# A decoder step on one core: the first root after the first condition group, and nine early weight slots at other places among the condition slots

## The chip, the cores and the metric

One core of a Trainium2 chip runs the whole kernel in one launch. The metric is the device time in microseconds (us) of one execution, as the median of several. What separates two versions in a measurement of this kernel is about 0.2% of it.

## What is computed

One step of a single-layer decoder for a prompt of 256 tokens and 8 samples of 4 tokens, 288 columns in all, with a model width of 2048. All data and weights are 32-bit floats. The stretch that the change touches is the start of the layer:

```python
ada = jnp.dot(jax.nn.silu(c), p["w_ada"]) + p["b_ada"]
sh1, sc1, gt1, sh2, sc2, gt2 = jnp.split(ada[:, None, :], 6, axis=-1)
h = _rmsnorm(x, p["g_norm1"]) * (1.0 + sc1) + sh1
... = _split_cols(jnp.dot(h, p["w_in"]))
```

`h` feeds every input projection and the two gates `sigmoid(gate_gdn)` and `sigmoid(gate_dsa)` of the merge. Behind this come the gated DeltaNet branch, the sparse attention branch, the merge, the output projection and the feed-forward part, whose weights are most of the 380 MB that the kernel reads.

## The kernel before, in words

Weights come from memory in slots of 512 KB: 4 tiles of 128 input rows by 256 output columns. SP's queue issues their loads in one fixed order; for the first stage that order is the list `FIRST`, made by `first_loads` (line 91). TensorE (PE), VectorE (DVE), ScalarE (ACT) and GpSimd (POOL) each run their own instruction list in program order and meet by semaphores.

**Condition slots.** The first stage computes shift and scale (`w_ada`, its first 4096 columns) in 16 groups `n` of four slots `s_`; condition slot 4n+s_ is number 0 to 63. `cond` (L2402) multiplies a slot straight from its raw buffer against `c_f`, 10 columns wide, 4 matmuls a slot (the trace counts two passes for each, so x8), and frees the buffer. There are 8 raw buffers: SP loads slot j+8 when PE has finished slot j. After the first slot of group n+1, `turn(n)` (L2444) transposes the result of group n; around it DVE copies (`cond_copy`, L1489) and adds the bias (`cond_bias`, L1496), which gives `ada`, and for odd n also `amul`. Two groups, 2m and 2m+1, finish the shift and scale of two tiles of `h`.

**The root.** ACT squares `x` (`square_quad`, L958), DVE adds tiles (`add_squares`, L1507), PE sums over partitions (`first_sum`, L2524), ACT takes the root as Ln and Exp (`rms(0)`, L951 and L953), and DVE multiplies `x` by it (`scale_x`, L1514). Then ACT writes `h` twice per tile, rounded and full (`round_pair`, L966 and L967), and DVE takes the rest (`lo_pair`, L1520). The samples' columns go by `samples` (L1530, L1532), `round_samples` (L973) and `lo_samples` (L1538).

**Early slots.** To give PE dense work in this stage, 12 slots of the gate weights are multiplied early: early slot e = 0 to 11 belongs to output group e mod 3 and needs tiles 4(e//3) to 4(e//3)+3 of `h`. For a slot ACT rounds the weights (`hi`, L934), POOL takes the rest (`lo`, L869), and PE runs `slot`: 16 matmuls with the rounded weights (L2462, L2463) and 8 with the rest (L2467), 288 columns each. Early slots have three buffers `raw_e`: the load of slot e waits until PE has done slot e-3. `EARLY_AT` says ahead of which condition slot each stands on PE and so, with a lead of `LEAD` = 4 places, in `FIRST`:

```python
for e in range(E_IN):
    p = run.index(("early", e))
    run.insert(max(0, p - LEAD), run.pop(p))
```

Behind condition slot 63, `FIRST` goes on with early slot 9, six key pages (`gather_k`), input slots 0 to 5, early slot 10, two index pages, early slot 11, the second part of the constants and eight more index pages. After the early slots PE goes on with the input projection, slots `in`.

Of the kernel before, what the change touches and what calls it, by code (L numbers as in the profile page):

```python
# [82 lines left out]

N_EARLY = 3
EARLY = [(e % N_EARLY, e // N_EARLY) for e in range(N_EARLY * (KT // KS))]
EARLY_AT = {(7, 0): (0,), (8, 0): (1,), (9, 0): (2,), (10, 0): (3,), (11, 0): (4,), (12, 0): (5,), (14, 0): (6,), (15, 4): (7, 8)}
E_IN = N_EARLY * (KT // KS - 1)
LEAD, RAW_E = 4, 3

# [215 lines left out]
def decoder_step(nc, A, O):  # L305
# [4 lines left out]
    with ctx:  # L310
# [248 lines left out]
        const_in, out_done = sem("const_in"), sem("out_done")  # L559
# [347 lines left out]
        def _(act):  # L907
# [11 lines left out]
            def hi(name, j, i=0, per=0):  # L919

                r, use = raw_at(name, j, i, per)
                q, cnt = split_at(name, j, i, per)
                act.wait_ge((early_in if name == "early" else raw_in)[r], use * 16 + 16)

                act.wait_ge(ring_free, cnt + freed(name, j))
                if (name, j) == ("go", 3):
                    last = max(k for k in range(NFILL) if raw_at("mix", k)[0] == 5)
                    act.wait_ge(raw_free[5], raw_at("mix", last)[1] + 2)
                if small(name, j):
                    A_(raw[r][:, :, P + H:P + H + IH], raw[r][:, :, P + 64:P + 64 + IH], ACT.Copy)  # L930
                    act.drain()
                    A_(w_hi[q][:, :, SMALL], raw[r][:, :, SMALL], ACT.Copy).then_inc(hi_ready, 1)
                    return
                A_(w_hi[q], raw_of(name, r), ACT.Copy).then_inc(hi_ready, 1)  # L934
# [25 lines left out]
            def round_pair(m):  # L960

                act.wait_ge(h_t, m + 1)
                act.wait_ge(xr_ready, m // 2 + 1)
                act.wait_ge(h_lo_ready, 2 * m + 2)
                for k in (2 * m, 2 * m + 1):
                    A_(h_hi[:, k, 0:SEQ], x[:, k, 0:SEQ], ACT.Identity, scale=amul[:, k, 0:1], bias=ada[:, k, 0:1])  # L966
                    last = A_(hf[:, k % HB, :], x[:, k, 0:SEQ], ACT.Identity, scale=amul[:, k, 0:1], bias=ada[:, k, 0:1])  # L967
                last.then_inc(h_hi_ready, 2)
# [28 lines left out]
            def early_gates():  # L997

                act.wait_ge(X["o"], UNITS)
                for g in range(N_EARLY):  # L1000
                    for c in range(CT):
                        last = A_(pd[:, CT * g + c, :], park[CT * g + c], ACT.Sigmoid)
                    last.then_inc(g_sig, 1)

            for q in range(4):
                square_quad(q)
            act.wait_ge(const_in, 48)
            rms(0)
            round_pair(0)
            round_pair(1)  # L1010
            round_samples(0)
            hi("early", 0)
            round_pair(2)
            hi("early", 1)
            hi("early", 2)
            round_pair(3)
            round_samples(1)
            hi("early", 3)
            round_pair(4)
            hi("early", 4)  # L1020
            hi("early", 5)
            round_pair(5)
            round_samples(2)
            hi("early", 6)
            round_pair(6)
            for e in (7, 8, 9):
                hi("early", e)
            round_pair(7)
            round_samples(3)
            hi("early", 10)  # L1030
# [448 lines left out]
        def _(dve):  # L1479
# [31 lines left out]
            def scale_x(q):  # L1511

                xq = x[:, 4 * q:4 * q + 4, :]
                T_(xq, xq, bank[7][:, 0:N].unsqueeze(1).to_broadcast([P, 4, N]), ALU.mult).then_inc(xr_ready, 1)  # L1514
# [30 lines left out]
            for n in range(2 * KT // CT):  # L1545
                if n >= 1:
                    cond_copy(n - 1)
                    if n == 1:
                        dve.wait_ge(const_in, 48)
                    cond_bias(n - 1)  # L1550
                if n in (2, 3):
                    add_squares(2 * n - 4)
                    add_squares(2 * n - 3)
                if n in (4, 5):
                    if n == 4:
                        dve.wait_ge(rs_ready, 1)
                    scale_x(2 * n - 8)
                    scale_x(2 * n - 7)
                if n == 5 or n in (8, 12):
                    samples(n // 4 - 1)  # L1560
                if n == 5:
                    lo_pair(0)
                if n == 6:
                    lo_pair(1)
                    lo_samples(0)
                if n >= 7 and n % 2:
                    lo_pair((n - 3) // 2)
                if n in (9, 13):
                    lo_samples((n - 5) // 4)
            cond_copy(2 * KT // CT - 1)  # L1570
            cond_bias(2 * KT // CT - 1)
            samples(3)
# [817 lines left out]
        def _(pe):  # L2390
# [148 lines left out]
            for n in range(2 * KT // CT):  # L2539
                for s_ in range(KT // KS):  # L2540
                    for e in EARLY_AT.get((n, s_), ()):
                        early(e)
                    cond(n, s_)
                    if s_ == 0 and n >= 1:
                        if n == 1:
                            pe.wait_ge(const_in, 48)
                        turn(n - 1)
                    if s_ == 3 and n in (2, 3):
                        first_sum(2 * n - 4)
                        first_sum(2 * n - 3)  # L2550
            early(E_IN - 2)
            turn(2 * KT // CT - 1)
            for e in range(E_IN - 1, len(EARLY)):
                early(e)
# [604 lines left out]
```

## Time and profile before

| | us |
|---|---|
| median of 3 runs | 1908.38 |
| lowest and highest | 1906.94, 1910.01 |
| the profiled execution, its own time | 1910.28 |
| its span in the trace | 1908.5 |
| PE busy | 1853.5 (97%) |
| POOL busy | 1181.0 (62%) |
| ACT busy | 809.6 (42%) |
| DVE busy | 635.2 (33%) |

The span runs from the first to the last instruction of the profiled execution, whose own time is 1.8 us more. Busy shares of PE count an instruction from its start to its modelled end. The stage of the change is the first 127 us of the span, 7% of it.

### The profile page before, as it was taken

To read this page: it belongs to the slowest core of one execution; us is meant where nothing else is said; L and a number is where in the kernel's file an instruction comes from. 1 tells how busy PE (TensorE), PEld (TensorE's weight loads), DVE (VectorE), ACT (ScalarE), POOL (GpSimd) and SP (SyncE) were. 2 spreads that over 40 slices of the span, in tenths; PEclk is the share of its full clock that TensorE was granted. 3 is DMA by queue.
4 is the path that set the end of the run, shared out by engine and by line. 5 is a ranking of instruction groups with operands and counts; after the bars stand their busy time and mean duration, and the time that the engine had idled before them with its cause. 6 is when DMAs were issued, how large, how long until landed. Compare 5 with 4: busy or idle time off the path is not lost.

```text
span 1908.5 us, 41545 instructions
## 1 busy us (share of the span) xinstructions
PE 1853.5 (97%) x16664; PEld 1743.8 (91%) x16664; DVE 635.2 (33%) x1792; ACT 809.6 (42%) x1372; POOL 1181.0 (62%) x508
## 2 busy tenths in 40 slices
PE   6989999999999999999999999999999999999997
PEld 2679999999888878888999999999999999999996
DVE  3225654443423332323533523321133221122333
ACT  3354445655423232324434655543344443344442
POOL 0357666665434434436876677777777777777773
PEclk9999999999999999999999999999999999999998
DMA  9986654443787878789765455555555455454552
GB/s 391 407 295 200 193 159 143 145 151 131 243 293 255 302 253 298 236 277 305 237 223 168 145 166 167 165 167 166 167 166 166 166 167 165 165 166 165 165 183 83
DMA packets 145662, 391.29 MB, mean 205 GB/s; under 512 B 27778, under 2 KB 36498, under 8 KB 144882
## 3 DMA queue, kind: packets, MB, share of 16 engines
q1 hardware_dynamic: 125536, 374.62, 58.2%
q10 hardware_dynamic: 19986, 14.70, 2.5%
q8 instruction: 101, 1.65, 0.4%
q14 instruction: 39, 0.32, 0.1%
HBM read 379.70 MB, written 8.88 MB: 204 GB/s over the span
## 4 chain that ended last, share of the span: by engine, by line
PE 91%; DMA 4%; DVE 3%; issue 1%; POOL 1%; ACT 1%; DVEq 0%; SPq 0%; ACTq 0%; POOLq 0%; PEldq 0%
PE bank L2462 27%; PE bank L2463 26%; PE bank L2467 26%; PE bank L2422 3%; DMA raw_a<-in_stream 2%; DMA raw_c<-in_stream 1%; PE bank L2965 1%; PE bank L2411 1%; PE bank L2396 1%; DMA raw_e<-in_stream 0%; POOL rest_a L869 0%; PE bank L2850 0%; PE bank L2699 0%; PE bank L2834 0%; DVE x L2386 0%
## 5 line engine op out<-in xcount | busy, mean ns | idle before, releaser
L869 POOL TENSOR_TENSOR rest_a<-raw_a,hi_a 128x1024 fp32r<-128x1024 f32 (+1 forms) x168 | 398.7, 2375 | 238.5 <-ACT hi_a L934 237.7
L2462 PE MATMUL bank<-h_hi,hi_a 128*128 128x288 f32 x1696 | 470.0, 303 | 5.1 <-ACT hi_a L934 4.6
L2463 PE MATMUL bank<-h_lo,hi_a 128*128 128x288 f32 x1696 | 460.2, 297 | 0.0
L2462 PEld LDWEIGHTS bank<-h_hi,hi_a 128*128 128x128 f32 x1696 | 321.8, 190 | 23.5 <-issue 17.9
L2463 PEld LDWEIGHTS bank<-h_lo,hi_a 128*128 128x128 f32 x1696 | 322.8, 190 | 0.2
L934 ACT ACTIVATE hi_a<-raw_a 128x1024 fp32r<-128x1024 f32 x165 | 174.6, 1060 | 280.4 <-PE bank L2467 209.7
L869 POOL TENSOR_TENSOR rest_b<-raw_b,hi_a 128x1024 fp32r<-128x1024 f32 x74 | 178.1, 2407 | 109.1 <-ACT hi_a L934 108.9
L2467 PE MATMUL bank<-h_hi,rest_a 128*128 128x288 f32 x1456 | 221.6, 294 | 1.3 <-POOL rest_a L869 1.3
L2467 PEld LDWEIGHTS bank<-h_hi,rest_a 128*128 128x128 f32 x1456 | 202.5, 188 | 1.8 <-POOL rest_a L869 1.8
L2462 PE MATMUL bank<-h_hi,hi_b 128*128 128x288 f32 x640 | 173.9, 298 | 0.0
L2463 PE MATMUL bank<-h_lo,hi_b 128*128 128x288 f32 x640 | 172.1, 295 | 0.0
L869 POOL TENSOR_TENSOR rest_a<-raw_a,hi_b 128x1024 fp32r<-128x1024 f32 (+1 forms) x56 | 133.0, 2374 | 52.9 <-ACT hi_b L934 52.8
L934 ACT ACTIVATE hi_a<-raw_b 128x1024 fp32r<-128x1024 f32 x74 | 78.3, 1058 | 118.7 <-PE bank L2467 98.1
L2462 PEld LDWEIGHTS bank<-h_hi,hi_b 128*128 128x128 f32 x640 | 120.1, 188 | 2.1 <-issue 1.5
L2463 PEld LDWEIGHTS bank<-h_lo,hi_b 128*128 128x128 f32 x640 | 120.5, 188 | 0.1
L869 POOL TENSOR_TENSOR rest_b<-raw_b,hi_c 128x1024 fp32r<-128x1024 f32 x39 | 93.5, 2398 | 40.2 <-ACT hi_c L934 40.2
L869 POOL TENSOR_TENSOR rest_a<-raw_a,hi_c 128x1024 fp32r<-128x1024 f32 x39 | 93.4, 2395 | 33.4 <-ACT hi_c L934 33.4
L869 POOL TENSOR_TENSOR rest_c<-raw_c,hi_b 128x1024 fp32r<-128x1024 f32 x39 | 93.7, 2403 | 28.3 <-ACT hi_b L934 28.3
L869 POOL TENSOR_TENSOR rest_c<-raw_c,hi_a 128x1024 fp32r<-128x1024 f32 x39 | 93.9, 2408 | 28.0 <-ACT hi_a L934 27.9
L2467 PE MATMUL bank<-h_hi,rest_b 128*128 128x288 f32 x720 | 109.4, 294 | 0.0
L2467 PEld LDWEIGHTS bank<-h_hi,rest_b 128*128 128x128 f32 x720 | 100.2, 188 | 0.0
L934 ACT ACTIVATE hi_b<-raw_a 128x1024 fp32r<-128x1024 f32 x55 | 58.3, 1060 | 98.2 <-PE bank L2467 98.2
(546 smaller groups left out, 3793.6 us busy)
## 6 DMA issues: line engine op xcount, KB each, us to landing
raw_a<-in_stream SPq DMA_DIRECT2D x364, 512.0 KB, 3.6
raw_b<-in_stream SPq DMA_DIRECT2D x179, 512.0 KB, 3.6
raw_c<-in_stream SPq DMA_DIRECT2D x94, 512.0 KB, 3.4
raw_m<-in_stream SPq DMA_DIRECT2D x27, 512.0 KB, 5.8
raw_e<-in_stream SPq DMA_DIRECT2D x12, 512.0 KB, 9.8
st<-in_state ACTq DMA_DIRECT2D x8, 512.0 KB, 5.8
st<-in_state SPq DMA_DIRECT2D x8, 512.0 KB, 6.5
out_state_s<-st ACTq DMA_DIRECT2D x8, 512.0 KB, 6.3
```

The source lines that it names most:

```text
L869: nc.gpsimd.tensor_tensor(rest_in(name, r)[:, :, cols], raw_of(name, r)[:, :, cols], w_hi[q].bitcast(f32)[:, :, cols], ALU.subtract).then_ ...
L934: A_(w_hi[q], raw_of(name, r), ACT.Copy).then_inc(hi_ready, 1)
L2396: return nc.tensor.transpose(out, in_, ident[0:n, 0:n])
L2411: last = MM(bank[4 + n % 2][32 * k:32 * k + NCP, 0:CT * P], c_f[:, s_ * KS + k, :], raw[r][:, k, :], start=(s_ == 0), stop=(s_ == KT // KS ...
L2422: last = MM(bank[2][32 * q:32 * q + NCP, 0:CT * P], c_f[:, AK * s_ + q // TB, :], raw_m[r][:, AK * (q % TB) + q // TB, :], start=(s_ == 0) ...
L2462: MM(banks[c][:, 0:N], w_, hi_of(k), start=(first and k == 0), stop=False)
L2463: ins = MM(banks[c][:, 0:N], w_, lo_of(k), start=False, stop=False)
L2467: ins = MM(banks[c][:, 0:N], rest_in(name, r)[:, k, c * P:(c + 1) * P], hi_of(k), start=False, stop=(last_ and k == KS - 1))
L2965: ins = MM(blk(7, b), kmask[pr, 4 * (m % 2) + b, :], u_s[pr, :], start=True, stop=True)
```

## The change

`EARLY_AT` places early slots 0 to 7 ahead of condition slots 22, 25, 28, 37, 40, 43, 53 and 56; before, slots 0 to 6 stood ahead of 28, 32, 36, 40, 44, 48 and 56. Behind condition slot 63 stand early slots 8 to 11 after `turn(15)`; before, slot 7 stood ahead of `turn(15)` and 8 to 11 behind it. `early_ln` (a Ln of one column) goes ahead of the squares on ACT. DVE adds all squares in group 1, PE sums them in one piece behind slot 9, and `scale_x`, `samples`, `lo_pair` and `lo_samples` stand one group sooner or more.

```diff
-EARLY_AT = {(7, 0): (0,), (8, 0): (1,), (9, 0): (2,), (10, 0): (3,), (11, 0): (4,), (12, 0): (5,), (14, 0): (6,), (15, 4): (7, 8)}
+EARLY_AT = {(5, 2): (0,), (6, 1): (1,), (7, 0): (2,), (9, 1): (3,), (10, 0): (4,), (10, 3): (5,), (13, 1): (6,), (14, 0): (7,), (15, 4): (8,)}
...
+            act.wait_ge(const_in, 48)
+            early_ln()
             for q in range(4):
                 square_quad(q)
-            act.wait_ge(const_in, 48)
             rms(0)
             round_pair(0)
             round_pair(1)
             round_samples(0)
             hi("early", 0)
+            hi("early", 1)
             round_pair(2)
-            hi("early", 1)
             hi("early", 2)
             round_pair(3)
             round_samples(1)
             hi("early", 3)
-            round_pair(4)
             hi("early", 4)
             hi("early", 5)
+            round_pair(4)
             round_pair(5)
             round_samples(2)
             hi("early", 6)
+            hi("early", 7)
             round_pair(6)
-            for e in (7, 8, 9):
-                hi("early", e)
+            hi("early", 8)
+            hi("early", 9)
             round_pair(7)
...
-                if n in (2, 3):
-                    add_squares(2 * n - 4)
-                    add_squares(2 * n - 3)
-                if n in (4, 5):
-                    if n == 4:
-                        dve.wait_ge(rs_ready, 1)
-                    scale_x(2 * n - 8)
-                    scale_x(2 * n - 7)
-                if n == 5 or n in (8, 12):
-                    samples(n // 4 - 1)
-                if n == 5:
+                if n == 1:
+                    for q in range(4):
+                        add_squares(q)
+                if n == 3:
+                    dve.wait_ge(rs_ready, 1)
+                    scale_x(0)
+                    scale_x(1)
+                if n == 4:
+                    samples(0)
                     lo_pair(0)
-                if n == 6:
                     lo_pair(1)
                     lo_samples(0)
-                if n >= 7 and n % 2:
-                    lo_pair((n - 3) // 2)
-                if n in (9, 13):
-                    lo_samples((n - 5) // 4)
+                    scale_x(2)
+                if n == 5:
+                    scale_x(3)
+                if n in (8, 12):
+                    samples(n // 4 - 1)
+                if n >= 6 and n % 2 == 0:
+                    lo_pair(n // 2 - 1)
+                    if n % 4 == 0:
+                        lo_samples(n // 4 - 1)
...
-                    if s_ == 3 and n in (2, 3):
-                        first_sum(2 * n - 4)
-                        first_sum(2 * n - 3)
-            early(E_IN - 2)
+                    if (n, s_) == (2, 1):
+                        for q in range(4):
+                            first_sum(q)
```

The first place is PE at the end of the stage, from the end of an early slot on: rows with 10x256 are condition slots, those with 128x10 a `turn`, and `h_hi` and `h_lo` with `hi_a` or `hi_b` the start of an early slot. Before, behind the end of early slot 6:

```order
L2467 MATMUL bank<-h_hi,rest_e 128x288 x8
L2411 MATMUL bank<-raw_a,c_f 10x256 x4
L2448 MATMUL bank<-consts,cond_u 128x10 x2
L2411 MATMUL bank<-raw_a,c_f 10x256 x12
L2411 MATMUL bank<-raw_b,c_f 10x256 x4
L2448 MATMUL bank<-consts,cond_t 128x10 x2
L2411 MATMUL bank<-raw_b,c_f 10x256 x4
L2411 MATMUL bank<-raw_c,c_f 10x256 x8
L2462 MATMUL bank<-h_hi,hi_a 128x288
L2463 MATMUL bank<-h_lo,hi_a 128x288
```

And now, behind the end of early slot 7:

```order
L2471 MATMUL bank<-h_hi,rest_e 128x288 x8
L2415 MATMUL bank<-raw_a,c_f 10x256 x4
L2452 MATMUL bank<-consts,cond_u 128x10 x2
L2415 MATMUL bank<-raw_a,c_f 10x256 x12
L2415 MATMUL bank<-raw_b,c_f 10x256 x4
L2452 MATMUL bank<-consts,cond_t 128x10 x2
L2415 MATMUL bank<-raw_b,c_f 10x256 x4
L2415 MATMUL bank<-raw_c,c_f 10x256 x8
L2452 MATMUL bank<-consts,cond_u 128x10 x2
L2466 MATMUL bank<-h_hi,hi_b 128x288
L2467 MATMUL bank<-h_lo,hi_b 128x288
```

The last eight condition slots now have early slot 7 ahead of them instead of behind, and the last `turn` follows them at once.

The second place is SP's queue at the same point, up to the load of early slot 9 (`raw_e` loads are early slots, the others condition slots; behind these rows come the key pages in both). Before:

```order
L704 DMA raw_c<-in_stream 128x1024 x2
L704 DMA raw_a<-in_stream 128x1024 x4
L710 DMA raw_e<-in_stream 128x1024
L704 DMA raw_b<-in_stream 128x1024 x2
L704 DMA raw_c<-in_stream 128x1024 x2
L704 DMA raw_a<-in_stream 128x1024 x4
L710 DMA raw_e<-in_stream 128x1024 x2
L704 DMA raw_b<-in_stream 128x1024 x2
L704 DMA raw_c<-in_stream 128x1024 x2
L710 DMA raw_e<-in_stream 128x1024
```

And now:

```order
L704 DMA raw_a<-in_stream 128x1024
L710 DMA raw_e<-in_stream 128x1024
L704 DMA raw_a<-in_stream 128x1024 x3
L710 DMA raw_e<-in_stream 128x1024
L704 DMA raw_b<-in_stream 128x1024 x2
L704 DMA raw_c<-in_stream 128x1024 x2
L704 DMA raw_a<-in_stream 128x1024 x4
L710 DMA raw_e<-in_stream 128x1024
L704 DMA raw_b<-in_stream 128x1024 x2
L704 DMA raw_c<-in_stream 128x1024 x2
L710 DMA raw_e<-in_stream 128x1024
```

Early loads move ahead of condition loads, but the same 64 condition slots and early slots 0 to 8 are issued ahead of early slot 9 in both.

## Rows read from the trace of the kernel before

**Rows 1.** Windows: length, busy us of PE, PEld, DVE, ACT, POOL, clock, DMA share, GB/s

```profile
2.00:98.00 96.00, 76.17 (x708) 43.81 (x712) 27.09 (x63) 29.76 (x45) 16.58 (x7) 0.95 1.02 407
120.00:130.00 10.00, 9.51 (x70) 9.37 (x71) 0.00 (x0) 6.55 (x16) 8.87 (x6) 1.00 0.44 149
130.00:140.00 10.00, 10.00 (x78) 10.00 (x76) 4.78 (x6) 7.12 (x11) 9.53 (x5) 1.00 0.82 256
```

**Rows 2.** Timeline of PE: start, us, line, tiles, [idle before it and its releaser]

```profile
100.92 0.62 PE L2411 MATMUL bank<-raw_b,c_f 128*10 128x256 f32 x8 [2.49 <-DMA raw_b<-in_stream]
104.67 1.05 PE L2411 MATMUL bank<-raw_c,c_f 128*10 128x256 f32 x8 [0.24 <-DMA raw_c<-in_stream]
105.64 0.61 PE L2462 MATMUL bank<-h_hi,hi_a 128*128 128x288 f32 x1
110.18 0.51 PE L2448 MATMUL bank<-consts,cond_u 128*128 128x10 f32 x4
114.34 0.40 PE L2462 MATMUL bank<-h_hi,hi_a 128*128 128x288 f32 x1 [0.35 <-DVE h_lo L1538]
116.56 1.21 PE L2467 MATMUL bank<-h_hi,rest_e 128*128 128x288 f32 x8
120.50 0.37 PE L2462 MATMUL bank<-h_hi,hi_a 128*128 128x288 f32 x1 [2.72 <-ACT hi_a L934]
```

**Rows 3.** Timeline of ACT: the rounding of early slot 10, and what ended its wait

```profile
119.18 1.06 ACT L934 ACTIVATE hi_a<-raw_e 128x1024 fp32r<-128x1024 f32 x1 [5.70 <-DMA raw_e<-in_stream]
```

**Rows 4.** Timeline of SP's queue: early slot 9, keys, input slots, early slot 10

```profile
95.95 0.33 SPq L710 DMA_DIRECT2D raw_e<-in_stream  x1
97.38 7.27 SPq L738 DMA_DIRECT2D kt_c<-in_ck  x6
104.69 3.04 SPq L704 DMA_DIRECT2D raw_a<-in_stream  x4
110.38 0.33 SPq L710 DMA_DIRECT2D raw_e<-in_stream  x1
```

**Rows 5.** Windows from 104 us to 118 us, columns as in rows 1

```profile
104.00:110.00 6.00, 5.75 (x35) 4.49 (x32) 0.42 (x1) 1.06 (x1) 4.12 (x2) 0.63 1.05 319
110.40:119.20 8.80, 7.02 (x51) 6.55 (x50) 1.83 (x6) 2.29 (x6) 0.00 (x0) 1.00 1.04 391
116.00:118.00 2.00, 1.77 (x14) 1.54 (x12) 0.00 (x0) 0.00 (x0) 0.00 (x0) 1.00 1.02 318
```

**Rows 6.** Windows at half clock, then one around the 2.72 us idle

```profile
40.00:44.00 4.00, 3.60 (x28) 1.60 (x28) 2.89 (x5) 2.54 (x6) 0.00 (x0) 0.57 1.02 409
47.00:51.00 4.00, 3.76 (x25) 2.01 (x26) 2.46 (x4) 2.73 (x5) 1.21 (x1) 0.57 1.02 405
77.00:82.00 5.00, 5.00 (x32) 4.33 (x30) 0.00 (x0) 0.10 (x1) 3.94 (x2) 0.66 1.03 410
101.00:109.00 8.00, 7.71 (x52) 4.57 (x51) 1.58 (x3) 1.56 (x2) 6.62 (x3) 0.57 1.06 347
118.00:122.00 4.00, 1.50 (x11) 1.54 (x12) 0.00 (x0) 2.34 (x4) 1.68 (x1) 1.00 1.05 424
```

**Rows 7.** Timeline of ACT, PE and DVE: squares, condition slots, scaling of `x`, early slot 4

```profile
16.64 2.22 ACT L958 ACTIVATE sq<-x 128x1152 f32<-128x1152 f32 x2 [3.12 <-DMA x<-in_x]
37.06 2.62 DVE L1514 TENSOR_TENSOR x<-x,bank 128x1152 f32<-128x1152 f32 x2 [2.06 <-ACT bank L953]
38.13 0.62 PE L2411 MATMUL bank<-raw_b,c_f 128*10 128x256 f32 x8 [0.75 <-DMA raw_b<-in_stream]
40.07 0.92 PE L2448 MATMUL bank<-consts,cond_t 128*128 128x10 f32 x4 [1.31 <-DVE cond_t L1489]
54.69 1.05 PE L2411 MATMUL bank<-raw_c,c_f 128*10 128x256 f32 x16
76.41 0.37 PE L2462 MATMUL bank<-h_hi,hi_a 128*128 128x288 f32 x1 [1.84 <-ACT hi_a L934]
```

**Rows 8.** Chain of waits: start, us, the piece between PE's slot 7 and ACT

```profile
110.38 8.78 DMA raw_e<-in_stream
```

## The prediction, made before the changed kernel was run

> **What bounds the kernel.** The busy table says PE 97%, which is an average; the first 127 us are another matter. I read the windows first, then PE's waits in order of time, then SP's queue, and ask which wait ends last before PE runs without a break.
>
> From 2 to 98 us the DMA engines are full: share 1.02 at 407 GB/s, while PE is busy 76.2 of 96 us [rows 1]. So in this stretch the loads set the pace and PE follows. A load of 512 KB (0.524 MB) takes 0.524 / 0.407 = 1.29 us. The last condition slot starts at 104.67 us, released by its load [rows 2]. Behind it PE does early slot 7 (from 105.64), `turn(15)` (110.18), early slots 8 and 9 (to 117.77), and then stands 2.72 us until 120.50, for ACT's rounding of early slot 10 [rows 2]. That rounding started at 119.18 and took 1.06 us, and what ended its wait was the load of early slot 10 [rows 3]. After this PE is busy 9.51 of 10 us (the missing 0.5 is the end of that wait) and then 10.00 of 10, with the DMA share at 0.44 [rows 1]: from 120.5 us on PE is the bound. The stage's outcome is thus one number, **the start of early slot 10 on PE**, and the clock at which PE goes on from there.
>
> **The change, part by part.**
>
> *Early slots moved forward.* PE's work is the same: 12 early slots, 64 condition slots, 16 turns. One early slot moves from behind condition slot 63 to ahead of it. Early slot 7 took 110.18 - 105.64 = 4.54 us in a stretch at the half clock; early slot 9 took 117.77 - 114.34 = 3.43 us at full clock [rows 2]. PE so reaches the end of early slot 9 sooner: the turn follows slot 63, less about 0.5 us for DVE's copy, and 4.54 + 0.35 us (slot 7 and the wait at 114.34) fall away, so 117.77 - 4.54 - 0.35 + 0.5 = 113.4 us. If PE's work were the bound that would be worth 4.4 us. It is not: early slot 10 needs its load.
>
> *When does the load of early slot 10 land?* It is issued behind early slot 9, six key pages and six input slots. Those six input slots are 3.15 MB, 7.7 us at 410 GB/s. It was issued at 110.38, directly behind PE's end of early slot 7, on which it waits by buffer [rows 4, 2]. In the changed kernel it needs not wait there, as slot 7 is done some 13 us sooner. But at 110.38 the input slots, issued from 104.69 on, were still queued: between 110.4 and 119.2 the engines moved 8.8 x 391 GB/s = 3.4 MB [rows 4, 5], which is nearly all of the input slots and slot 10 itself. An earlier issue does not pass them. Bytes ahead of it are the same in both orders: the moved early loads all stand ahead of slot 9 before and after. So it lands at 119.2 again, and the gain is **0**. The other bound is a gap in the queue: between 104 and 110 us the rate is 319 GB/s instead of 407 [rows 5, 1], which is 6 x 88 = 528 KB short, 1.3 us. If that came from SP, which took 7.27 us over the six key pages and got to the input slots only at 104.69 [rows 4], then the changed kernel, whose SP is not held up by early slot 6 and may start the keys some 2.5 us sooner, gets up to **1.3 us** back. I take 0, because the DMA share in this window is 1.05, no lower than elsewhere: the engines were busy, with key pages whose pieces are short. Two index pages, also in short pieces, stand in the dip to 318 GB/s at 116 to 118 us, again with a share of 1.02 [rows 5].
>
> *What replaces the work.* From 113.4 to 120.5 us PE now stands still, some 7 us instead of 2.7. Its clock is the new cost. The trace shows four stretches at the half clock, 1.2 instead of 2.4 GHz, each behind idle time or thin work [rows 6]: time x (1 - clock) is 1.72, 1.72, 1.70 and 3.44 us. The idle of 2.49 us before 100.92 was followed by the longest, that of 2.72 us before 120.50 by none (clock 1.00 from 118 to 122) [rows 2, 6]. So the lower bound is 0 and the upper 3.4 us. Seven idle microseconds are longer than any of these, and behind them PE is the bound, so that what the clock takes is not hidden. I take **+1.7 us**, the price of three of the four. The Trainium skill ("TensorE: Matmul & The Clock Gate", section on oscillation of the clock gate) says that PE waiting for loads between bursts of dense work falls back to half clock, and advises to keep the dense work together; by it this change, which takes early slots out of the end and leaves a longer hole there, should cost time. The row at 120.50 shows that a hole of 2.7 us need not; no row has one of 7.
>
> *The earlier root.* The sums on PE move from behind slots 11 and 15 to behind slot 9, and the table load of Ln goes ahead of the squares, where ACT waits for `x`. The root should be there near 30 us instead of just before 37.06, when `scale_x` starts [rows 7], so early slot 0 can stand ahead of condition slot 22. All of this lies under full loads: gain 0 by itself. The wait of 1.31 us at 40.07, where `turn` stood for DVE's copy behind `scale_x` [rows 7], may go, and PE then waits for a load instead. `early_ln` adds one wait on ACT for the constants, ahead of the squares; ACT waits 3.12 us for the second half of `x` before 16.64 [rows 7], which hides it; without that cover the root would be later, but still well ahead of slot 22.
>
> *ACT's order.* The roundings of early slots 4 and 5 now stand ahead of `round_pair(4)`; the wait of 1.84 us before 76.41 on PE [rows 7] goes. It too was under full loads: 0.
>
> **Sum.** Loads 0, work 0, clock +1.7, against the profiled execution's own 1910.28 us: 1912.0. That execution is 1.9 us above the median of the runs; against the median 1908.38 it gives **1910.1 us**, +0.09%. The rest of the kernel only shifts.
>
> **The rivals.**
>
> *The clock holds* (as after the idle of 2.72 us): 1908.4.
>
> *The queue had a gap*, and SP's earlier issue closes it: -1.3 us, that is 1907.1 with the clock held and 1908.8 with the loss. For it: the dip begins where SP is late. Against it: the DMA share.
>
> *PE's work was the bound after all*: early slot 10 is rounded earlier because its load no longer waits for early slot 7. Then the 4.4 us count, plus the 2.7 of waiting if the load comes at once: 1904.0 down to 1901.3. For it: its issue at 110.38 is released by PE, and the chain of waits goes through it (8.78 us from 110.38 [rows 8]). Against it: 8.8 us from issue to landing are the time of seven loads, the queue ahead of it.
>
> *A long spell at half clock*, 3.4 us: 1911.8.
>
> *Slower: the raw buffers run dry.* Three early slots now stand in seven condition slots (22, 25, 28). Condition slot 20 landed at 38.13 [rows 7]; with early slots 0 and 1 now ahead of it or behind it, slot 21 lands three loads later, near 42 us, and slot 28 another eight later, near 52. At full clock PE needs 3 x 3.43 us for the early slots and some 0.55 us for each condition slot (1.05 for two at 54.69 [rows 7]) and turn, about 15 us, and ends slot 28 near 57; if the first 5 us run at half clock, near 59 to 60. Slot 28's buffer takes slot 36, whose place in the queue, nine loads on, comes near 64, so 4 us are left. It decides when PE is at half clock throughout: then the stretch takes 25 us, PE frees the buffer near 68, and the engines stand some 4 us and 2 more from issue to first data: +6 us, with the clock loss 1916. For it: from 40 to 44 and 47 to 51 us the clock was at half [rows 6]. Against it: neither spell lasted 4 us.
>
> **How the numbers follow.** Loads as before with a clock loss of 1.7: 0.47, the forecast. Clock holds: 0.17. Gap in the queue: 0.14. PE's work counts: 0.05. Long half clock: 0.09. Buffers dry: 0.08. About 0.2% (3.8 us) is what a measurement of this kernel can tell from no change, so faster means below 1904.6 and slower above 1912.2. Faster is PE's work counting and a little more, 0.08; slower is the dry buffers and the part of the long half clock that scatter lifts over the line, 0.11; within it 0.81. The range leaves out the two outer cases: from 1906.5 (gap closed, clock held, less 0.6 for scatter; the three runs of before span 3 us) to 1912.6 (the long half clock plus 0.8).
>
> **What would show it.** Right: the condition slot 63 starts at 104 to 105 us, early slot 10's rounding at 119 us released by its load, PE idle for 6 to 7 us before it, then a half clock for some 3.4 us, and the DMA at 405 to 410 GB/s from 2 to 98 us. The rate between 104 and 110 us tells about the gap: as before by my account, near 400 if SP caused it. Wrong: early slot 10 rounded before 117 us; DMA below 400 GB/s between 50 and 70 us (dry buffers); or a clock of 1.00 behind the long idle.

## The result, and the profile after

| | before | after |
|---|---|---|
| median (8 runs each) | 1907.32 | 1914.01 |
| lowest and highest | 1905.69, 1910.01 | 1911.38, 1915.16 |
| ratio, 95% interval | | 1.0024 [1.0013, 1.0035] |
| the profiled execution, its span | 1910.28, 1908.5 | 1912.94, 1911.1 |
| PE busy, POOL busy | 1853.5, 1181.0 | 1854.4, 1180.4 |

The changed kernel is slower by 0.24%. The two medians lie 6.7 us apart and the ratio stands for 4.6 us; beside the 35 runs of the kernel before in the first experiments (median 1909.01) the median is 5.0 us later. I go by the ratio. PE's work is the same; the time is in where PE stands. The timeline of PE (start, us, line, tiles, idle before it and its releaser) answers to [rows 2]:

```profile
91.37 1.04 PE L2415 MATMUL bank<-raw_b,c_f 128*10 128x256 f32 x8 [3.11 <-DMA raw_b<-in_stream]
97.21 1.49 PE L2471 MATMUL bank<-h_hi,rest_e 128*128 128x288 f32 x8
102.26 1.23 PE L2471 MATMUL bank<-h_hi,rest_e 128*128 128x288 f32 x8
108.36 0.61 PE L2452 MATMUL bank<-consts,cond_t 128*128 128x10 f32 x4 [1.93 <-DVE cond_t L1491]
110.93 0.61 PE L2452 MATMUL bank<-consts,cond_u 128*128 128x10 f32 x4 [0.55 <-DVE cond_u L1491]
116.11 0.40 PE L2466 MATMUL bank<-h_hi,hi_a 128*128 128x288 f32 x1 [1.30 <-DVE h_lo L1540]
118.33 1.22 PE L2471 MATMUL bank<-h_hi,rest_e 128*128 128x288 f32 x8
123.38 0.58 PE L2466 MATMUL bank<-h_hi,hi_a 128*128 128x288 f32 x1 [3.83 <-ACT hi_a L934]
133.20 0.68 PE L2489 MATMUL bank<-h_hi,rest_a 128*128 128x288 f32 x4
```

Early slot 10 starts at 123.38 us instead of 120.50, 2.88 us later, behind a hole (PE standing still) of 3.83 us. The last row is the first work behind the early slots that can be named on its own, the first small slot's matmuls with the rest. I call its start **M** from here on. M is 133.20, and was:

```profile
128.23 0.68 PE L2485 MATMUL bank<-h_hi,rest_a 128*128 128x288 f32 x4
```

So 4.97 us are lost by then: 2.88 at early slot 10, and 2.1 more between there and M. The second part is the clock, as the windows show (length, busy us by engine, clock, DMA share, GB/s; they answer to [rows 1, 5, 6]):

```profile
2.00:98.00 96.00, 74.28 (x649) 45.54 (x650) 24.67 (x60) 30.63 (x46) 18.81 (x8) 0.88 1.02 404
98.00:104.00 6.00, 6.00 (x63) 4.40 (x61) 0.42 (x1) 0.00 (x0) 0.00 (x0) 1.00 0.95 354
104.00:110.00 6.00, 4.07 (x66) 2.36 (x64) 1.56 (x5) 3.97 (x6) 1.80 (x1) 1.00 0.76 260
109.00:110.00 1.00, 1.00 (x22) 0.47 (x21) 0.18 (x1) 0.07 (x1) 1.00 (x1) 1.00 0.48 141
110.00:111.00 1.00, 0.45 (x9) 0.07 (x1) 0.42 (x1) 0.00 (x0) 1.00 (x2) 1.00 0.29 80
122.00:128.00 6.00, 4.62 (x19) 4.65 (x20) 0.00 (x0) 3.57 (x7) 4.83 (x3) 0.50 0.96 359
130.00:140.00 10.00, 10.00 (x77) 10.00 (x76) 0.05 (x1) 5.86 (x10) 6.60 (x5) 1.00 0.42 124
```

Between 104 and 110 us the DMA share is 0.76 instead of 1.05, and in the microsecond from 110 it is 0.29: **the queue ran dry**. Its cause is in SP's timeline, which answers to [rows 4]:

```profile
92.47 7.16 SPq L704 DMA_DIRECT2D raw_b<-in_stream  x2
99.73 0.84 SPq L704 DMA_DIRECT2D raw_c<-in_stream  x2
101.01 0.33 SPq L710 DMA_DIRECT2D raw_e<-in_stream  x1
102.44 7.27 SPq L738 DMA_DIRECT2D kt_c<-in_ck  x6
109.75 2.02 SPq L704 DMA_DIRECT2D raw_a<-in_stream  x4
113.00 0.44 SPq L710 DMA_DIRECT2D raw_e<-in_stream  x1
```

SP issues in order. At 92.47 it comes to condition slots 60 and 61, which take the buffers of slots 52 and 53. Slot 52 started only at 91.37, behind a wait of 3.11 us for its load. Slot 53 now stands behind early slot 6 on PE, and PE was at the half clock there: early slot 6 took 5.40 us (93.22 to 98.62), early slot 7 behind it 3.38. SP gets through at 99.63, and the key pages start at 102.44 instead of 97.38. The rate is down to 354 GB/s from 98 us on, ahead of the keys, and their 7.27 us of issuing now run beside an emptying queue. Of the 5.06 us, 2.6 are left where the load of early slot 10 is issued (113.00 instead of 110.38, since in the kernel before it waits for early slot 7), and 2.9 where it lands. The chain of waits (start, us, what) goes through just these pieces, between condition slots and early slot 10:

```profile
97.41 1.28 PE bank L2471 x8
98.69 1.46 PE bank L2415 x24
100.17 0.41 SPq L704
...
104.56 0.27 SPq L726
104.86 0.15 SPq L726
105.27 0.54 SPq L738
...
113.00 9.02 DMA raw_e<-in_stream
122.04 1.06 ACT hi_a L934
```

L726 is `page_of`, the read of the page's number from the table: a key page costs SP 0.42 us for that ahead of 0.54 us of issue, and with the idle between them one page goes out every 1.3 us. A slot of 512 KB costs SP 0.33 to 0.65 us and the engines 1.29. A key page is 128 KB, so while SP issues pages the queue empties.

Of the 4.97 us at M, 2.6 are left at the end (the last group of the last norm's matmuls starts at 1894.49 us before and 1897.12 after). From 480 to 900 us PE waits for DVE 6.7 us in sum before and 5.0 after, so 1.7 us come back there, most of them here:

```profile
480.00:600.00 120.00, 117.40 (x1633) 100.67 (x1632) 38.67 (x113) 40.74 (x67) 49.06 (x23) 1.00 0.81 267
```

Before, PE was busy 115.83 of these 120 us.

### The profile page after: what moved, and what is told of

It is laid out like the page before. It is cut to its first block, busy times and chain, and to the rows that moved or that the text cites. A ratio compares the mean times of both kernels' runs of the same rounds, so it can differ in the third digit from the quotient of the medians.

```text
span 1911.1 us, 41545 instructions
## 1 busy us (share of the span) xinstructions
PE 1854.4 (97%) x16664; PEld 1748.4 (91%) x16664; DVE 630.7 (33%) x1792; ACT 810.4 (42%) x1373; POOL 1180.4 (62%) x508
## 4 chain that ended last, share of the span: by engine, by line
PE 90%; DMA 3%; DVE 3%; issue 1%; POOL 1%; SPq 1%; ACT 0%; DVEq 0%; POOLq 0%; ACTq 0%; PEldq 0%
PE bank L2466 27%; PE bank L2467 26%; PE bank L2471 26%; PE bank L2426 3%; DMA raw_b<-in_stream 2%; PE bank L2968 1%; PE bank L2415 1%; PE bank L2400 1%; POOL rest_a L869 0%; DMA raw_e<-in_stream 0%; DMA raw_a<-in_stream 0%; PE bank L2853 0%; PE bank L2837 0%; PE bank L2702 0%; DVE x L2390 0%
```

## The experiments

Each ran five rounds beside the kernel before on the same chip. The runs whose names begin with e shared one chip; those with f, g1 to g3, and g4 ran on three others, so times are compared by their ratio to the kernel before. M is read from one execution of each. In the diffs, minus lines are the kernel named, plus lines the run.

**Two parts of the change, each without the other.** `e1_root_only` is the changed kernel with the old places of the early slots, and with ACT's roundings in the old order to match (not shown):

```diff
-EARLY_AT = {(5, 2): (0,), (6, 1): (1,), (7, 0): (2,), (9, 1): (3,), (10, 0): (4,), (10, 3): (5,), (13, 1): (6,), (14, 0): (7,), (15, 4): (8,)}
+EARLY_AT = {(7, 0): (0,), (8, 0): (1,), (9, 0): (2,), (10, 0): (3,), (11, 0): (4,), (12, 0): (5,), (14, 0): (6,), (15, 4): (7, 8)}
...
+            early(E_IN - 2)
```

> The changed order of the root, the squares and DVE's groups, with the early slots at their old places. Theory (queue): early slots 6 and 7 ahead of condition slots 53 and 56 hold the raw buffers, SP falls behind, the load queue runs short from 99 to 111 us, early slot 10's load lands 2.9 us later and the longer hole costs 2.1 us of clock; none of that is here, so the time is that of before within 0.1% (1906.5 to 1909 us) and early slot 10 is rounded at 119 to 120 us. Rival (root): the new order on DVE, ACT and PE costs by itself; then +0.2% or more is left.

`e2_seven_last` keeps the new places but for early slot 7:

```diff
-... (13, 1): (6,), (14, 0): (7,), (15, 4): (8,)}
+... (13, 1): (6,), (15, 4): (7, 8)}
...
+            early(E_IN - 2)
```

> The changed kernel with early slot 7 alone put back behind condition slot 63. Theory (queue): with one early slot less ahead of slots 56 to 63 the buffers come free sooner, SP starts the key pages before 100 us, the gap from 104 to 111 us mostly closes, early slot 10 is rounded before 120.5 us, PE's hole before it is under 3.5 us, and the loss shrinks from 5 us to 0 to 1.5 us. Rival (root, or the first dense group 22, 25, 28): the loss stays at 4 to 5 us.

Measured: e1 1911.06 against 1909.01, ratio 1.0009 [0.9998, 1.0021]; e2 1910.64, 1.0005 [0.9994, 1.0016]. M is 131.1 in e1 and 129.5 in e2. The rounding of early slot 10 starts at 120.10 and at 119.16 us. Early slot 10 starts on PE at 121.41 in e1 and at 120.47 in e2. So with slot 7 at its old place the load lands when it did before, and that slot's move is worth 3.7 of the 5.0 us at M; the 1.3 us that e2 keeps are all clock (9.06 us from early slot 10 to M, against 7.73 before). The order of root and groups is not free either, which the prediction had at 0: of e1's 2.9 us, 0.9 are the later load and 2.0 the clock (9.73 us from early slot 10 to M). In e1, PE's turn waits for DVE, whose copy of the group now stands behind `lo_pair`, and behind this wait the clock is 0.79 from 92 to 100 us (1.00 before); early slot 6 ends later, the load of early slot 9, which takes a buffer after it, goes out at 98.06 (95.95 before), and keys and input slots follow it (PE's timeline, then SP's, then two windows of e1):

```profile
91.06 0.61 PE L2451 MATMUL bank<-consts,cond_t 128*128 128x10 f32 x4 [2.03 <-DVE cond_t L1490]
121.41 0.58 PE L2465 MATMUL bank<-h_hi,hi_a 128*128 128x288 f32 x1 [4.97 <-ACT hi_a L934]
```

```profile
98.06 0.33 SPq L710 DMA_DIRECT2D raw_e<-in_stream  x1
99.48 7.58 SPq L738 DMA_DIRECT2D kt_c<-in_ck  x6
```

```profile
104.00:108.00 4.00, 3.55 (x39) 2.62 (x28) 0.42 (x1) 1.06 (x1) 4.00 (x3) 1.00 0.70 206
120.00:124.00 4.00, 2.59 (x11) 2.62 (x12) 0.00 (x0) 3.40 (x6) 2.77 (x2) 0.50 0.98 412
```

The same emptying queue, from a smaller delay. e2's expectation came true; both of e1's were missed, since its time lies above 1909 and by less than 0.2%, and its rounding just behind 120 us. On time neither e1 nor e2 can be told from no change.

**The clock alone.** `e6_filler` puts 28 matmuls whose result nobody reads into the hole:

```diff
             for e in range(E_IN - 1, len(EARLY)):
+                if e == E_IN + 1:
+                    pe.wait_ge(bias_done, 2 * KT // CT - 1)
+                    for k in range(28):
+                        MM(bank[4][:, 0:N], h_hi[:, k % 4, 0:P], h_hi[:, k % 4, :], start=True, stop=True)
                 early(e)
```

> The changed kernel with 28 dense matmuls into a free bank between early slots 9 and 10, 3.7 us of work in the hole of 3.8 us. If the idle hole is what brings the half clock, the clock stays at 1.00 and 2.1 us of the 5 us loss go (ratio near 1.0014). If the clock falls by the work before 115 us or by chance, nothing is won and the time is that of the changed kernel (1.0024) or up to 1 us more.

```profile
124.34 0.37 PE L2466 MATMUL bank<-h_hi,hi_a 128*128 128x288 f32 x1 [0.97 <-ACT hi_a L934]
```

```profile
122.00:128.00 6.00, 5.03 (x37) 4.68 (x36) 0.00 (x0) 3.73 (x8) 3.84 (x2) 1.00 1.02 381
```

The clock of that window is 1.00 instead of 0.50. From early slot 10's start (124.34; its load came 1.0 us later in this execution, by nothing that the edit touches) to M (132.1) are 7.7 us, against 9.8 after and 7.7 before. So the half clock costs **2.1 us** between early slot 10 and M, shown. In time this is 1912.82, 1.0017 [1.0008, 1.0027]; that is 0.0007 less than the change, but the intervals overlap, so on time the gain is not shown. Up to the hole e6 is a second execution of the changed orders, and it repeats what the first showed: 256 GB/s at a share of 0.76 from 104 to 110 us (260 and 0.76), and the turn behind DVE's copy at 108.40 (108.36). The Trainium skill ("TensorE: Matmul & The Clock Gate", section "HAM oscillation — how this bites in real kernels") says that PE which waits for loads between bursts starts the next burst at the half clock; behind the hole of 3.83 us the trace agrees (0.50 from 122 to 128 us), and here work without use in the hole prevented it.

**Keys out of the way, first try.** `e3_after_keys_behind` moves the keys of the changed kernel behind early slot 10:

```diff
-    return run + last[0:1] + [("keys", 0, 6)] + [("in", j) for j in range(RAW_I)] + last[1:2] \
-        + [("index", 0, 2)] + last[2:] + [("consts", 1), ("index", 2, 10)]
+    return run + last[0:1] + [("in", j) for j in range(RAW_I)] + last[1:2] \
+        + [("keys", 0, 6), ("index", 0, 2)] + last[2:] + [("consts", 1), ("index", 2, 10)]
```

> The changed kernel with the six key pages loaded behind early slot 10 instead of ahead of the input slots. Theory (queue): SP's 7.3 us over the key pages no longer fall where the queue is short; early slot 10's load is issued near 109.5 us and its rounding starts at 115 to 118 us; PE has no hole of over 1 us before it and no half clock behind it; 5 to 6 us less than the changed kernel, 1906 to 1908.5 us. Rival (the buffers held by PE are all that counts, the key pages are hidden): early slot 10 is rounded at 120 us or later and the gain is under 2 us.

Measured: 1912.79, 1.0017 [1.0005, 1.0029], where 1906 to 1908.5 was expected. Slot 10 is rounded at 116.6 us as expected, 5.4 us sooner. The places of the early slots are those of the changed kernel, and with the keys away the rate from 108 to 112 us is 369 GB/s instead of 172:

```profile
108.00:112.00 4.00, 3.56 (x28) 1.55 (x28) 0.50 (x3) 0.78 (x1) 4.00 (x2) 0.57 0.94 369
```

But slot 11 is behind the keys now (SP, then PE):

```profile
111.87 7.27 SPq L738 DMA_DIRECT2D kt_c<-in_ck  x6
119.97 1.79 SPq L732 DMA_DIRECT2D ik_c<-in_cik  x2
121.80 0.60 SPq L710 DMA_DIRECT2D raw_e<-in_stream  x1
```

```profile
127.17 0.58 PE L2466 MATMUL bank<-h_hi,hi_b 128*128 128x288 f32 x1 [4.13 <-ACT hi_b L934]
```

A hole of the same size, at the next slot; M is 133.7. The theory of the keys holds for the landing of slot 10; in time nothing was won, because the place was badly chosen.

**Keys behind all early slots.** `f1_before_keys_last` does it to the kernel before, `f2_after_keys_last` to the changed one (there with early slot 10 ahead of the input slots). For f1 the list becomes:

```diff
+    return run + last[0:1] + [("in", j) for j in range(RAW_I)] + last[1:] \
+        + [("consts", 1), ("keys", 0, 6), ("index", 0, 10)]
```

> The kernel before, with the load order behind early slot 9 changed: input slots, early slots 10 and 11, the constants, and only then key and index pages. If the place of early slot 10's load in the queue sets the stage, it is rounded at 115 to 116 us instead of 119.2, PE has no hole before it, and the input projection starts 2 to 3 us sooner than before: ratio 0.9985 to 0.999. If PE's own work or the pages behind are the bound, or the late constants are missed, no gain (1.000 or more).

> The changed kernel, with early slots 9 and 10, input slots, early slot 11, constants, then key and index pages. Queue theory: the late condition slots (done near 110 us) stay, but early slot 10's load no longer is: rounded before 117 us, early slot 11's before 119, no hole over 1.5 us, clock at 1.00; 5 to 6 us less than the changed kernel, so near before or 1 us under it (ratio 0.999 to 1.000). If the loss comes from what lies ahead of 105 us (root, raw buffers), it stays at 1.002.

Measured: 1911.93 against 1908.41, 1.0017 [1.0008, 1.0026], and 1911.88, 1.0017 [1.0008, 1.0027]. Both missed in time. At the place that they aim at both were right: early slot 10 is rounded at 114.8 and 113.5 us, and M is 126.1 and 125.3, 2.1 us ahead of before, and 7.9 ahead of the changed kernel. SP is held up at slots 60 and 61 in f2 too (6.26 us), and yet its rate from 104 to 110 us is 408 GB/s: here the late SP alone does not empty the queue. From 104 to 108 us (before, then f1) the keys show in the kernel before as well:

```profile
104.00:108.00 4.00, 3.75 (x22) 2.49 (x19) 0.42 (x1) 1.06 (x1) 2.62 (x2) 0.50 1.06 303
104.00:108.00 4.00, 3.43 (x22) 2.46 (x18) 0.42 (x1) 1.06 (x1) 2.66 (x2) 0.50 1.02 405
```

But all pages now stand in one block ahead of the input slots 6 and on, and the gain is lost to them (SP and PE of f1):

```profile
116.91 7.36 SPq L738 DMA_DIRECT2D kt_c<-in_ck  x6
125.11 11.67 SPq L732 DMA_DIRECT2D ik_c<-in_cik  x10
136.82 0.59 SPq L704 DMA_DIRECT2D raw_a<-in_stream  x1
```

```profile
141.65 0.61 PE L2462 MATMUL bank<-h_hi,hi_a 128*128 128x288 f32 x1 [3.61 <-ACT hi_a L934]
```

The first index unit starts on PE at 179.8 us in f1 (175.8 before).

**Early slots spread evenly.** `f3_spread` has nine of them among the condition slots, `f4_spread_keys_last` the same with early slots 9 to 11 ahead of the input slots and the keys last:

```diff
+EARLY_AT = {(5, 2): (0,), (6, 2): (1,), (7, 2): (2,), (9, 0): (3,), (10, 0): (4,), (11, 1): (5,), (12, 3): (6,), (13, 3): (7,), (14, 3): (8,)}
...
-            for e in range(E_IN - 1, len(EARLY)):
+            for e in range(E_IN, len(EARLY)):
```

> The changed kernel with nine early slots ahead of condition slots 22, 26, 30, 36, 40, 45, 51, 55 and 59, at least four apart, and the old load order. If crowding (two or three early slots within seven condition slots) is what starves the queue, the rate stays above 400 GB/s to 104 us and early slot 10 is rounded at 119 to 120.5 us; but PE is done with early slot 9 at 110 us, stands 8 to 9 us and goes on at half clock, so the stage still ends 1.5 to 3 us later than before (ratio 1.001). If the number of slots moved forward is what counts, not their spacing, it is as late as the changed kernel or later (1.0024 or more).

> The same spread places, with early slots 9, 10 and 11 loaded right behind the last condition slot, then input slots, constants, key and index pages. If loads are the bound up to 105 us and PE's work behind, nothing stands between: early slots 9 to 11 run from 106 to 117 us, the input projection starts 7 to 10 us sooner than before, ratio 0.995 to 0.9965. If PE, with nine early slots ahead, falls behind the loads and holds the buffers, or the input slots and constants now come late, the gain is under 4 us.

Measured: 1917.09, 1.0042 [1.0028, 1.0055], and 1916.05, 1.0038 [1.0024, 1.0052]. Both missed: M is 137.8 and 136.1. In f3, SP waited for PE 53.7 us in sum from 30 to 110 us, once for 8.3, and the rate fell ahead of the keys:

```profile
98.00:104.00 6.00, 5.88 (x57) 4.21 (x57) 0.60 (x2) 0.00 (x0) 0.00 (x0) 0.90 0.57 208
```

With the keys last in f4 nearly all of it stays, so here the keys are not the main cause. What fits is the buffers, argued and not tested apart: each early slot between condition slots is 3.4 us at full clock and up to 5.4 at half (early slots 7 and 6 above) in which no raw buffer comes free, and the more of them stand ahead of slot 63, the longer SP waits.

**Pages one by one.** The pages go between the slots of the input stage, where SP has time: `g1_before_pages_between` from the kernel before, `g2_after_pages_between` from the changed one, `g3_seven_last_pages_between` from e2. In g2 and g3 the load of early slot 10 also goes ahead of the input slots (`last[0:2]`). For g1:

```diff
+    return run + last[0:1] + [("keys", 0, 0)] + [("in", j) for j in range(RAW_I)] + [("index", 0, 0)] + last[1:] \
+        + [("consts", 1)]
...
-                    pages = [("index", k) for k in range(10, 16)] + [("values", k) for k in range(16)]
+                    pages = [("index", k) for k in range(16)] + [("values", k) for k in range(16)]
...
-                                gather_v(*(gather_k(k) if k >= 6 else page_of(k)))
+                                gather_v(*gather_k(k))
```

> The kernel before, in whose first list of loads no key and no index page is left: behind the early slots 9, 10 and 11 and six input slots comes the input stage, and each of its turns of SP takes one page (index 0 to 15, then keys and values 0 to 15) between two slots. Nothing is left out. Queue theory (SP's blocks of pages, 7.27 us for six key pages, and the slots behind them, cost PE time wherever the block stands; interleaved they cost none): early slot 10 is rounded near 115 us as in the run with the keys last, the first small slot's own matmuls stand near 126.1 on PE, and, unlike there (179.8), the first index unit comes 2 us earlier than in the kernel before too, near 173.7 against 175.8. Ratio 0.9985 to 0.9995. The last pages are issued near 250 us, ahead of their use at 257. Rival (the 2 us are given back wherever: PE waits elsewhere, for values of DVE or for the late pages): index unit at 175.8 or later, ratio 1.000 or above.

> The changed kernel with the same treatment: early slots 9 and 10, six input slots, early slot 11, the second constants, and all pages one by one in the input stage. Nothing is left out. Queue theory: the change was slower only because PE held the buffers in front of SP's block of key pages, so without that block it is no slower than the kernel before, and moving work ahead begins to pay: early slot 10 rounded near 113.5, first small slot's own matmuls near 125.3 (128.2 before, 133.2 after the change), index unit near 173, and the ratio 0.998 to 0.9995, within 0.0007 of the same treatment of the kernel before. Rival (the table itself costs, by the buffers that early slots 6 and 7 hold): ratio 1.001 or above, and over 0.001 behind the other run.

> The changed kernel with early slot 7 back behind condition slot 63, and the pages one by one in the input stage, as in the other two. Nothing is left out. Queue theory: the table's middle way; early slot 10 rounded at 113 to 114, first small slot's own matmuls near 125.5, ratio 0.998 to 0.9995, at or below the other two. Rival (turn and slot 7 at the end cost PE's own time once the loads are early): first small slot's matmuls 2 to 3 us behind the run with slot 7 moved.

Measured: 1912.5 against 1908.44, 1.0022 [1.0013, 1.0032]; 1913.3, 1.0023 [1.0013, 1.0032]; 1921.92, 1.0070 [1.0056, 1.0084]. All three missed, and each place is in its trace. In g1, M is 124.4 and the first index unit 172.0, 3.8 us ahead of before, as far as expected. Then one wait takes it all (PE, g1):

```profile
258.74 1.96 PE L2617 MATMUL bank<-kt_c,q_m 128*32 128x260 f32 x16 [5.12 <-DMA v_c<-in_cv]
```

The last value page is issued at 255.40, close to the 250 us that I expected and said to be early enough; but PE, ahead by 3.8 us, asks at 253.6. g2 has the same wait (5.1), and M at 128.9, 4.5 us behind g1. That doesn't show that the changed places cost 4.5 us without the keys: f2, with the same places and the same order of loads up to early slot 11, has M at 125.3, 0.9 us ahead of f1. The two traces part earlier. Slot 52 starts on PE at 91.09 us in f2 and at 92.53 in g2, and the clock from 92 to 98 us is 0.57 in g2 and, as this window shows, 0.72 in f2:

```profile
92.00:98.00 6.00, 6.00 (x47) 5.42 (x50) 0.18 (x1) 0.00 (x0) 3.12 (x2) 0.72 1.02 414
```

So M of one execution can differ by 3.6 us for the same order (on two chips here), mostly with the clock: 1.4 us at slot 52 have become 3.0 at slot 53, behind early slot 6. A cost of the places by themselves isn't shown: on time g2 and g1 are 1.0023 and 1.0022, f2 and f1 both 1.0017. In g3 the load of early slot 10 stands ahead of the input slots in SP's order and waits for early slot 7 to give its buffer free, which this kernel has last; SP stands with everything behind it for over 15 us (SP, g3):

```profile
97.23 15.54 SPq L710 DMA_DIRECT2D raw_e<-in_stream  x2
112.91 2.07 SPq L704 DMA_DIRECT2D raw_a<-in_stream  x4
```

That is a fault of my order and tells nothing about the change.

**Two index pages at a time.** `g4_before_two_pages` is g1 with

```diff
-                    pages = [("index", k) for k in range(16)] + [("values", k) for k in range(16)]
+                    pages = [("index", k) for k in range(0, 16, 2)] + [("values", k) for k in range(16)]
...
                                 gather_ik(k)
+                                gather_ik(k + 1)
```

> The kernel before with the pages in the input stage, as in the run g1_before_pages_between, but two index pages go between two slots, so that all pages are issued eight slots sooner (near 225 us instead of 255). Nothing is left out. Theory of the late pages: what that run lost was one wait of 5.1 us on PE for the value pages at 253 us; with the pages in time it goes, and the start of the first index unit stays near 172.0 (175.8 before), 3.8 us ahead. Of these, about 1.5 us are absorbed behind 480 us, where DVE's chain of states paces PE (cond_rows began 5.0 us late after the change and the last norm 2.7 us late). Ratio 0.998 to 0.9995. Rival (nothing gained in the first 130 us reaches the end, since DVE's chain behind 480 us absorbs gains whole, and losses in part): cond_rows near 489, the last norm at 1895 or later, ratio 1.000 or above.

Measured: **1904.69** (11 runs, 1902.08 to 1908.07) against 1908.35, ratio 0.9979 [0.997, 0.9989], faster than the kernel before beside it, and so than the changed one by its ratio. Windows of g4:

```profile
98.00:110.00 12.00, 9.28 (x74) 5.70 (x63) 1.84 (x4) 4.82 (x7) 6.94 (x3) 0.72 1.03 410
110.00:120.00 10.00, 9.64 (x73) 9.41 (x72) 1.83 (x6) 4.88 (x9) 3.44 (x3) 1.00 0.87 342
220.00:260.00 40.00, 40.00 (x309) 39.13 (x308) 24.31 (x71) 19.22 (x28) 28.86 (x13) 1.00 0.58 189
```

The rate stays at 410 GB/s through the last condition slots, PE has no hole in front of early slot 10, M is 125.2 (3.0 ahead), and nothing waits at 253. The gain reaches the end: the last group of the last norm's matmuls starts at 1890.95 against 1894.49, 3.5 us ahead. Neither of my guesses that DVE's chain would swallow 1.5 us or all of it came true.

## Why the prediction was right in its direction and wrong in its step and its size

The direction was right (0.09% slower forecast, 0.24% measured), the size too small. The measured median of 1914.01 lies above the stated range, which ended at 1912.6; carried over by the ratio to the 1908.38 that the prediction started from it is 1913.0, with an interval from 1910.9 to 1915.1 that spans this end. It fell in the part above 1912.2 that had a chance of 0.11. That the direction came out is in part luck: the clock loss from which it was forecast came (2.1 us), but behind a hole that the late load made and not an early PE, and 2.9 of the 5.0 us at M came from a step that was put at 0. By its own steps:

- **Loads set the pace to 98 us, PE is the bound from early slot 10 on.** Right. PE is busy 10.00 of 10 us behind M.
- **"An earlier issue does not pass them. Bytes ahead of it are the same in both orders", so "it lands at 119.2 again".** This step failed. The bytes are the same, but the argument takes for granted that the queue is never empty. The change kept buffers of slots 52 and 53 busy, SP reached the key pages 5.06 us later, and by 110 us the engines stood at a share of 0.29. The load landed at 122.04, and that is +2.9 us where the sum has 0. e2 shows the one part of the cause (with slot 7 back, 119.16) and e3 the other (with the keys behind it, 116.6).
- **The gap in the queue.** The prediction read 319 GB/s at a share of 1.05 [rows 5] as short pieces, and not as a gap; the bound it gave to a gap was 1.3 us, and only as a gain. The share said nothing about it: with the keys away the rate is 405 GB/s at a share of 1.02 (f1). That SP's 7.27 us could become a loss, if SP came to them later, wasn't priced. The keys do cost already in the kernel before: without their block, M is 2.1 us (f1), 3.0 (g4) and 3.8 (g1) sooner.
- **"SP is not held up by early slot 6 and may start the keys some 2.5 us sooner."** Wrong in sign. Only the wait for the buffer `raw_e` had gone; the wait for raw buffers behind early slots 6 and 7 took its place.
- **The dry buffers**, the rival on the slower side, were the right mechanism. It was looked for only at slots 22 to 28, where the DMA keeps 408 GB/s from 50 to 70 us, and priced there at 6 us. It came at slots 53 and 56, at 2.9 us, and it needed the keys behind it. With all slots spread (f3) it came in full. The 2 us that this rival counts from an issue to the first data stand in no row; in g3 the rate is 0 until 113.0 us, and the issue that ends this is at 112.4.
- **The clock, +1.7 us.** Right in kind, measured at 2.1, behind a hole of 3.83 us and not of 7. The hole came otherwise than forecast: PE was done with early slot 9 at 119.55 us, not at 113.4. The prediction kept condition slot 63 at 104 to 105 us, as if only the loads set it; the last two slots came at 109.34, behind early slot 7, the half clock at early slot 6 and the turn's wait of 1.93 us for DVE, and two more waits for DVE (0.55 and 1.30 us) followed. Had the load landed when it did before, this PE would have waited about 1 us (120.50 less 119.55).
- **The earlier root, 0.** Alone (e1) it costs 2.9 us at M, 0.9 by the load and 2.0 by the clock, and it begins with DVE's copy behind `lo_pair`; in time 1.0009, whose interval holds 1. e1's 2.9 and the 3.7 of slot 7 do not add up to the 5.0, so the parts are not independent.

The list of signs would have told it: the rounding at 122 instead of 119 us, and a hole of 3.8 instead of 6 to 7. Condition slot 63 near 110 us instead of 104 to 105 was the third sign. In e2, which has neither delay in full, M is 1.3 us late and the time 1.0005 [0.9994, 1.0016].

What stays open: how much of M is the clock's chance from one execution to the next (f2 and g2 differ by 3.6 us at M), since each run has one trace; whether the changed places cost anything once the keys are out of the way; and g4's treatment wasn't tried on the changed kernel. That the keys are part of the cause is shown at the landing of early slot 10 and at M, but no run that moved them in the changed kernel became faster than the kernel before. e2's 2.9 us at the landing is no more than the scatter between f2 and g2, so slot 7's share is the less certain part; the changed kernel's own delay came twice, in its trace and in e6's.

## What to carry to other kernels

When work on one engine is moved ahead of slots whose buffers a queue is waiting for, equal bytes ahead of a load don't make equal landing times: follow the issuing queue through the move, and look what small, slow issues stand where it comes late. Put many small transfers between large ones, one or two at a time and early enough for their first use, and never in a block at the place where the pace passes from loads to computation. And price a slot's move by how long it keeps buffers, not only by what it takes on its own engine.

## What was not expected of the hardware

- A page of 128 KB whose number SP reads from a table costs SP 1.3 us (7.27 us from the first issue to the end of the sixth; 0.42 of each is the read), while 512 KB from a fixed place cost 0.33 to 0.65 us. In such a block the rate fell to 141 GB/s at a share of 0.48, and to 80 at 0.29 just behind it. The Trainium skill ("DMA: Bandwidth & Descriptors", section "Anatomy of one DMA — SWDGE (gpsimd) path") says that a wait for a semaphore stands on the issuing sequencer and not on the DMA engines. g3, whose loads are issued by SP and not by GpSimd, agrees: SP stood 15.54 us, the last four condition slots in `raw_a` had given their buffers free by 99.7 us, and the input slots that take them went out only at 112.91, with the engines at 0 GB/s from 108 to 112 us.
- The length of a hole does not tell what the clock does behind it. PE fell to the half clock behind 3.83 us (after), 4.97 (e1) and 4.13 (e3), behind 1.82 us in part (e2, 0.70 in the four microseconds from 120), and not behind 2.72 us in the kernel before [rows 2, 6]. e6, with 28 matmuls in the hole, kept the clock at 1.00.
